# All four 64x64 quarters of the TensorE array in a delta-rule loop

**Trace summary.** One profiled execution on the slowest core, in us unless ns is written; L12 is line 12 of the kernel. 1 busy time (PEld: TensorE's weight loads), 2 busy tenths in 40 slices (PEclk: granted clock), 3 DMA queues, 4 the chain that ended last, 5 costly groups with the idle time before them and its releaser, 6 DMA issues.

```text
span 4421.7 us, 45760 instructions
## 1 busy us (share of the span) xinstructions
PE 4282.6 (97%) x19204; PEld 2247.7 (51%) x19204; DVE 1722.3 (39%) x2821; ACT 846.8 (19%) x1603; POOL 799.8 (18%) x528
## 2 busy tenths in 40 slices
PE   8999999999998999999999999889999999999999
PEld 4458444444444446664444444664489544444444
DVE  4635363333325223332699331453533422222301
ACT  2114130000002113221232211443134200000000
POOL 5212043324200210000263200000000022212310
PEclk9999999999999999999999999999999999999999
DMA  5420001111111110000111120001000121111121
GB/s 194 162 85 1 29 29 43 43 48 38 48 38 70 44 73 13 13 20 29 38 38 38 38 76 31 31 15 60 33 37 4 49 76 38 48 48 38 68 77 45
DMA packets 52572, 215.52 MB, mean 49 GB/s; under 512 B 5857, under 2 KB 7393, under 8 KB 50449
## 3 DMA queue, kind: packets, MB, share of 16 engines
q1 hardware_dynamic: 47808, 168.58, 10.9%
q0 software_dynamic: 4560, 44.02, 2.6%
HBM read 193.71 MB, written 18.87 MB: 48 GB/s over the span
## 4 chain that ended last, share of the span: by engine, by line
PE 90%; DVE 5%; ACT 2%; POOL 1%; issue 1%; DMA 1%; SPq 0%; DVEq 0%; POOLq 0%; ACTq 0%
PE bank L474 31%; PE bank L183 29%; PE bank L2719 4%; PE bank L2537 4%; PE bank L1700 2%; PE bank L1753 2%; PE bank L2730 2%; PE bank L1736 1%; PE bank L1739 1%; PE bank L2480 1%; PE bank L2461 1%; PE bank L1716 1%; PE bank L2660 1%; PE bank L2708 1%; DVE ABC L2994 1%
## 5 line engine op out<-in xcount | busy, mean ns | idle before, releaser
L183 PE MATMUL bank<-H,ring 128*128 128x512 f32 x1920 | 836.4, 596 | 11.4 <-ACT H L371 5.4
L183 PEld LDWEIGHTS bank<-H,ring 128*128 128x128 f32 x1920 | 365.9, 191 | 472.1 <-issue 455.9
L183 PE MATMUL bank<-ABC,ring 128*128 128x512 f32 x1200 | 520.8, 594 | 3.0 <-POOL ABC L1654 2.6
L183 PEld LDWEIGHTS bank<-ABC,ring 128*128 128x128 f32 x1200 | 227.2, 191 | 287.0 <-issue 280.5
L474 PE MATMUL bank<-H,ring 128*128 128x512 f32 x736 | 323.4, 592 | 0.8 <-ACT ABC L1799 0.8
L2067 DVE SCALAR_TENSOR_TENSOR bank<-ABC,params,bank 128x1024 f32<-128x1024 f32 x184 | 237.3, 1290 | 8.0
L474 PEld LDWEIGHTS bank<-H,ring 128*128 128x128 f32 x736 | 139.8, 190 | 177.1 <-issue 177.1
L474 PE MATMUL bank<-H,X 128*128 128x512 f32 x400 | 179.9, 592 | 0.7 <-POOL H L825 0.7
L474 PE MATMUL bank<-X 128*128 128x512 f32 x400 | 179.9, 592 | 0.2 <-POOL X L464 0.2
L2537 PE MATMUL bank<-H 64*64 64x64 f32 x5088 | 168.0, 219 | 9.6 <-DVE H L3126 6.2
L2537 PEld LDWEIGHTS bank<-H 64*64 64x64 f32 x5088 | 158.8, 135 | 14.5 <-DVE H L3126 5.3
(11 more groups left out here) (534 smaller groups left out, 6075.8 us busy)
## 6 DMA issues: line engine op xcount, KB each, us to landing
ABC<-in_ada SPq DMA_DIRECT2D x48, 512.0 KB, 5.4
ring<-in_gu SPq DMA_DIRECT2D x44, 512.0 KB, 4.2
ring<-in_up SPq DMA_DIRECT2D x32, 512.0 KB, 4.1
ring<-in_down SPq DMA_DIRECT2D x32, 512.0 KB, 4.3
ring<-in_conv_in SPq DMA_DIRECT2D x24, 512.0 KB, 4.2
ring<-in_ffn SPq DMA_DIRECT2D x16, 704.0 KB, 4.8
ring<-in_proj SPq DMA_DIRECT2D x16, 512.0 KB, 5.8
ring<-in_mix SPq DMA_DIRECT2D x16, 512.0 KB, 4.4
```

The source lines that it names most:

```text
L183: mm = nc.tensor.matmul(bank[:, 2 * (m % 2) + h, :], ring[:, s % RING, k * P:(k + 1) * P], rhs(k)[:, h * HALF:(h + 1) * HALF], start=(k == ...
```

**Starting point.**

| what | value |
|---|---|
| median of 3 runs | 4432.93 us (4424.25 to 4434.91) |
| the profiled execution's own time | 4423.68 us |
| its span in the trace | 4421.7 us |
| TensorE busy (whole span) | 97% |
| the loop, first to last matmul of `product` | 3231.7 to 3467.9 us |
| mean granted TensorE clock (1 is full speed) | 0.991 |

**Task.**

```python
def wkv7_scan(r, w, k, v, a, b):                 # (B, S, H=8, Dh=64), B=1, S=1024
    def step(state, inp):                        # state (B, H, 64, 64)
        r_t, w_t, k_t, v_t, a_t, b_t = inp
        sa = jnp.einsum('bhij,bhj->bhi', state, a_t)
        state = (state * w_t[:, :, None, :] + sa[..., None] * b_t[:, :, None, :]
                 + v_t[..., None] * k_t[:, :, None, :])
        return state, jnp.einsum('bhij,bhj->bhi', state, r_t)
    ...
    _, y = lax.scan(step, state0, xs)
    return jnp.moveaxis(y, 0, 1)
```

**Modification.** A helper yields the matmuls of a product head pair by head pair. Gram matrices, turns, the products with the values, with the state and with u that come out transposed get `cross=True`: a head that sits in one half of the rows writes its result into the other half. `beside` alternates between the matmuls of two products, a straight one and a crossed one. The loop's order is rearranged to form such couples, one semaphore for the Grams becomes three, one for the turns becomes two, and ScalarE and VectorE follow the new order. The number and shape of all matmuls, masks and copies stay as they are.

The loop's pairs, in the new order, are: `t_ak v` beside `v t_r`; `x3` alone; `a state` beside `state r`; `u` alone; `inv3` alone; `inv_t3` beside `k v`; `x4` beside `b u`; `gram_a` alone; `gram_b` alone; `inv4` and `inv_t4` beside the wide `gram_k`; `x1` beside `out`; `x5` beside `b_turn`; `inv1` beside `k_turn`; `inv_t1`, `inv_t5`, `x2` alone; `inv2` beside `v_turn`; `inv_t2` alone.

```diff
-            def product(b, lhs, rhs, width=L, start=True, stop=True):
+            def head_products(b, lhs, rhs, cross, width=L, start=True, stop=True):
+
                 for q in range(4):
-                    for rows in halves:
-                        mm = nc.tensor.matmul(bank[rows, b, q * width:(q + 1) * width], lhs(q)[rows], rhs(q)[rows],
+                    for e in range(2):
+                        rows, to = halves[e], halves[1 - e if cross else e]
+                        mm = nc.tensor.matmul(bank[to, b, q * width:(q + 1) * width], lhs(q)[rows], rhs(q)[rows],
                                               start=start and (q == 0 or stop), stop=stop, skip_group_check=True)
+                        if e:
+                            yield mm
+
+            def alone(these):
+                for mm in these:
+                    pass
                 return mm
+
+            def beside(these, those):
+                for first, second in zip(these, those):
+                    pass
+                return first, second
...
-                    product(6, whole(t_ak[c % 3]), whole(v_tok3[c % 3]), stop=False)
-                    product(7, whole(v_tok3[c % 3]), lambda q: t_r[c % 3][:, q, L:2 * L], stop=False)
-                    if c:
-                        pe.wait_ge(*rw_dve.after(0, f"state{c - 1}"))
-                    product(6, tokens(a_, c), whole(state), start=False).then_inc(*rw_pe.did(f"x_in{c}"))
-                    product(7, whole(state), tokens(r_, c), start=False, stop=False)
+                    beside(head_products(6, whole(t_ak[c % 3]), whole(v_tok3[c % 3]), False, stop=False),
+                           head_products(7, whole(v_tok3[c % 3]), lambda q: t_r[c % 3][:, q, L:2 * L], True, stop=False)
+                           )[1].then_inc(*rw_pe.did(f"values{c}"))
...
-                    level_x(3, c1, 3)
+                    alone(level_x(3, c1, 3)).then_inc(*rw_pe.did(f"x3_{c1}"))
+                if c >= 0:
+                    if c:
+                        pe.wait_ge(*rw_dve.after(0, f"state{c - 1}"))
+                    pe.wait_ge(*rw_pe.after(0, f"values{c}"))
+                    beside(head_products(6, tokens(a_, c), whole(state), True, start=False),
+                           head_products(7, whole(state), tokens(r_, c), False, start=False, stop=False)
+                           )[0].then_inc(*rw_pe.did(f"x_in{c}"))
...
-                    product(6, whole(inv_t[c % 3]), whole(x_in)).then_inc(*rw_pe.did(f"u{c}"))
+                    alone(head_products(6, whole(inv_t[c % 3]), whole(x_in), False)).then_inc(*rw_pe.did(f"u{c}"))
...
                     pe.wait_ge(*rw_act.after(0, f"inv_t3_{c1}"))
                     pe.wait_ge(*rw_dve.after(0, f"x4_{c1}"))
-                    level_inv(4, c1, 4)
-                    level_inv_t(4, c1, 5)
+                    if c2 < NCH:
+                        for (last, last_t), last_k in zip(zip(level_inv(4, c1, 4), level_inv_t(4, c1, 5)), gram_k):
+                            pass
...
                 if c2 < NCH:
                     pe.wait_ge(*rw_act.after(0, f"inv1_{c2}"))
-                    level_x(2, c2, 2)
-                    if c >= 0:
-                        pe.wait_ge(*rw_act.after(0, f"out{c}"))
-                    turned(4, tokens(b_, c2))
-                    turned(7, tokens(k_, c2)).then_inc(*rw_pe.did(f"bk_turn{c2}"))
+                    alone(level_x(2, c2, 2)).then_inc(*rw_pe.did(f"x2_{c2}"))
                     pe.wait_ge(*rw_act.after(0, f"inv_t1_{c2}"))
                     pe.wait_ge(*rw_dve.after(0, f"x2_{c2}"))
-                    level_inv(2, c2, 1)
-                    level_inv_t(2, c2, 0)
-                    turned(2, tokens(v_, c2)).then_inc(*rw_pe.did(f"v_turn{c2}"))
+                    last, last_v = beside(level_inv(2, c2, 1), turned(2, tokens(v_, c2)))
+                    last.then_inc(*rw_pe.did(f"inv2_{c2}"))
+                    last_v.then_inc(*rw_pe.did(f"v_turn{c2}"))
+                    alone(level_inv_t(2, c2, 0)).then_inc(*rw_pe.did(f"inv_t2_{c2}"))
```

More of the change, by code:

```diff
@@ L2217, in build @@
             rw_pe = steps("rwkv_tensor", rolling(
[3 rows of a table removed]
[4 rows of a table added]
             rw_act = steps("rwkv_scalar", "eye " + rolling(
                 ("x_in", 0), ("u", 0), ("inv3_", 1), ("inv_t3_", 1), ("ident", 2), ("inv4_", 1), ("inv_t4_", 1), ("out", 0),
-                ("inv1_", 2), ("inv_t1_", 2), ("inv_t5_", 1), ("btok", 2), ("ktok", 2), ("inv2_", 2), ("inv_t2_", 2), ("vtok", 2)))
+                ("btok", 2), ("inv1_", 2), ("ktok", 2), ("inv_t1_", 2), ("inv_t5_", 1), ("inv2_", 2), ("vtok", 2), ("inv_t2_", 2)))
             rw_dve = steps("rwkv_vector", rolling(
-                ("x3_", 1), ("sum", 0), ("state", 0), ("x4_", 1), ("inv0_", 2), ("t_ab", 2), ("inv_t0_", 2), ("t_ak", 2),
+                ("x3_", 1), ("x4_", 1), ("sum", 0), ("state", 0), ("inv0_", 2), ("t_ab", 2), ("inv_t0_", 2), ("t_ak", 2),
                 ("t_r", 2), ("x1_", 2), ("x5_", 1), ("x2_", 2)))
@@ L2337, in b3_gpsimd @@
                 nc.gpsimd.tensor_tensor(bonus[:, m, :], bonus[:, m, :], v_[:, m, :], ALU.mult).then_inc(*prep_pool.did(f"bonus{m}"))
-            pool.wait_ge(*rw_pe.after(0, f"bk_turn{NCH - 1}"))
+            pool.wait_ge(*rw_pe.after(0, f"k_turn{NCH - 1}"))
             pool.wait_ge(mix_spilled, 16)
@@ L2550, in level_x @@
             def level_x(n, c, b):
-                product(b, whole(t_ab[c % 2]), whole(inv[c % 2])).then_inc(*rw_pe.did(f"x{n}_{c}"))
+                return head_products(b, whole(t_ab[c % 2]), whole(inv[c % 2]), False)
             def level_inv(n, c, b):
-                product(b, whole(inv_t[c % 3]), whole(x_lev[n])).then_inc(*rw_pe.did(f"inv{n}_{c}"))
+                return head_products(b, whole(inv_t[c % 3]), whole(x_lev[n]), False)
             def level_inv_t(n, c, b):
-                product(b, whole(x_lev[n]), whole(inv_t[c % 3])).then_inc(*rw_pe.did(f"inv_t{n}_{c}"))
+                return head_products(b, whole(x_lev[n]), whole(inv_t[c % 3]), False)
             def turned(b, src):
                 for q in range(4):
-                    for rows in halves:
-                        mm = nc.tensor.matmul(bank[rows, b, q * L:(q + 1) * L], src(q)[rows], ident[rows, rows],
+                    for e in range(2):
+                        rows, to = halves[e], halves[1 - e]
+                        mm = nc.tensor.matmul(bank[to, b, q * L:(q + 1) * L], src(q)[rows], ident[rows, rows],
                                               start=True, stop=True, skip_group_check=True)
-                return mm
+                        if e:
+                            yield mm
             for i in range(-2, NCH):
@@ L2588, in b3_tensor @@
                     pe.wait_ge(*rw_act.after(0, f"x_in{c}"))
-                    product(6, whole(inv_t[c % 3]), whole(x_in)).then_inc(*rw_pe.did(f"u{c}"))
+                    alone(head_products(6, whole(inv_t[c % 3]), whole(x_in), False)).then_inc(*rw_pe.did(f"u{c}"))
                 if 0 <= c1 < NCH:
-                    pe.wait_ge(*rw_act.after(0, f"vtok{c1}"))
+                    pe.wait_ge(*rw_act.after(0, f"inv_t2_{c1}"))
                     pe.wait_ge(*rw_dve.after(0, f"x3_{c1}"))
[L2593 to L2599, removed]
-                    pe.wait_ge(*rw_act.after(0, f"inv3_{c1}"))
-                    level_x(4, c1, 3)
+                    alone(level_inv(3, c1, 4)).then_inc(*rw_pe.did(f"inv3_{c1}"))
+                    if c >= 0:
+                        pe.wait_ge(*rw_act.after(0, f"u{c}"))
+                        keys_values = head_products(6, whole(k_tok[c % 3]), whole(v_tok3[c % 3]), True, stop=False)
+                        beside(level_inv_t(3, c1, 5), keys_values)[0].then_inc(*rw_pe.did(f"inv_t3_{c1}"))
+                    else:
+                        alone(level_inv_t(3, c1, 5)).then_inc(*rw_pe.did(f"inv_t3_{c1}"))
+                    pe.wait_ge(*rw_act.after(0, f"inv3_{c1}"))
+                    if c >= 0:
+                        x4, update = beside(level_x(4, c1, 3), head_products(6, whole(b_tok[c % 3]), whole(u_), True, start=False))
+                        x4.then_inc(*rw_pe.did(f"x4_{c1}"))
+                        update.then_inc(*rw_pe.did(f"state{c}"))
+                    else:
+                        alone(level_x(4, c1, 3)).then_inc(*rw_pe.did(f"x4_{c1}"))
                 if c2 < NCH:
@@ L2604, in b3_tensor @@
                         pe.wait_ge(*rw_act.after(0, f"vtok{c1}"))
-                    product(2, tokens(a_, c2), tokens(b_, c2))
-                    product(0, tokens(b_, c2), queries_and_a(c2), width=2 * L)
-                    product(1, tokens(k_, c2), queries_and_a(c2), width=2 * L).then_inc(*rw_pe.did(f"gram{c2}"))
+                    alone(head_products(2, tokens(a_, c2), tokens(b_, c2), True)).then_inc(*rw_pe.did(f"gram_a{c2}"))
+                    alone(head_products(0, tokens(b_, c2), queries_and_a(c2), True, width=2 * L)).then_inc(*rw_pe.did(f"gram_b{c2}"))
```

(75 more changed lines are left out.)

**Outcome.** About level: a run takes 0.26% less time than it did.

The kernel after takes 4420.07 us (median of 9 runs, 4413.23 to 4424.23), the kernel before 4427.12 us in the 9 runs that stand beside it (4422.36 to 4437.36). These two medians differ by 7.1 us. The ratio on record is 0.9974, with a 95% interval of 0.9965 to 0.9982, faster by a quarter of a per cent or some 11 us; it fits the median of 4432.2 us that the kernel before had in its 14 runs beside the experiments. So the gain is clear of noise, and its size lies between 7 and 12 us.

A forecast was written before the change was run, and what follows sets the result against it. The prediction took small-matmul pace and waits between matmuls to bound the loop. With no overlap gain, 1.7 us of lost cover less about 0.5 us idle gave 1.2 us a step, 18 us over 15 steps: 4448 us, range 4392 to 4462.

The forecast's parts named there:

- What bounds the loop before: In the loop, TensorE is never short of work (49.02 of 50 us); only small-matmul pace and waits can move the time.
- The cost of the new order: In the loop, lost cover for copies of u, x2 and inv_t3's wait: 1.2 us per step, 18 us over 15 steps.
- The third: In each loop step, `inv_t3` waits about 0.3 us for u.
- The four quarters: In the loop's paired products, full overlap would cut a step's matmul work from about 14.0 to 9.4 us; this was doubted.
- The rival: In the loop, quarters run together: 13.1 instead of 14.6 us a step, near 4409 us; faster by over 0.3% had chance 0.37.
- the "twelve" products: In a loop step, twelve of 28 products, counting the wide one as such, stand beside another on the other quarters.

The follow-up runs named there:

- e1: The kernel after with every product straight again, same new order and waits, only two of four quarters used: 4447.47 us, ratio to before 1.0035.
- e2: The kernel after plus three loops of extra 64x64 matmuls that wait for nothing, ahead of its loop: alternated 53.1 us for 1,920 records, straight 28.4 us for 960.
- e5: The kernel after with the 2 MB load of the kept attention output held back until the loop's last matmul is done: 4418.05 us, ratio to before 0.9967.

**Why the prediction was wrong.**

I predicted 4448 us, slower than before; it took 4420.07, faster than the 4427.12 beside it.

**What bounds the loop before.** The claim was that TensorE is never short of work there and that only the pace of small matmuls and the waits between them count. For the kernel before that was right: busy 49.02 of 50 us. For the kernel after it left out a third term, the supply of TensorE's instructions.

**The cost of the new order: right in kind, a little too large.** I put it at 1.2 us a step, 18 us in all, from three copies that no longer had other matmuls to cover them. The kernel with the new order but only straight products took 4447.47 us, 15.1 us more in the loop than before, nearly the 4448 us of the prediction; a step took 15.61 us instead of 14.63, 1.0 more. 13.8 us of the 15.1 are waits of TensorE for copies: 0.63 us a step for the copy of x2 and 0.45 for that of x_in. The third, 0.3 us for the copy of u, does not show as a wait in the steps.

**The four quarters: wrong, and this is the step that failed.** I doubted that products on crossed quarters overlap with straight ones, and the 4448 us have no gain from them. That was my own estimate: no row showed crossed quarters at work, and no run shows a gain of zero. In its place the runs showed 26.0 us in the loop, between e1 and the kernel after. A stream of 64x64 matmuls without waits, alternated two straight, two crossed, settles it. Within a burst the trace shows four records, two straight and two crossed, per 0.058 us: 14.6 ns each beside 29.6 ns for straight ones alone. Nor did matmuls start in program order there: where one loop of matmuls followed another, straight ones of the later loop started at 3250.80, 3250.96 and 3251.07 us, crossed ones of the earlier loop at 3250.90, 3251.00 and 3251.11. I took my doubt for the likeliest case, although no row spoke for it. The loop before has straight products only, so its trace could not decide.

**The rival: right that the quarters run together, its gain too large.** I gave the case that they do 4409 us, 24 us less than before, from 9.4 us of matmul work and 3.8 us of waits, 13.1 us a step. (The 9.4 us hold for eight couples and one group of three; the "twelve" products of the text was a miscount that the sum did not use.) Measured were 13.96 us a step in the steady part. Neither term of the sum came out by itself: the waits for copies that the trace shows are some 23 us in 220, 1.5 us a step, and TensorE is busy for 39.67 of 50 us, 11.1 us a step; a busy stretch includes the 0.2 us by which its last record outlasts its start (the median record is 0.218 us long), and how the rest divides was not separated. A term that was missing is the supply of instructions, 20.6 us in the loop, some 1.3 us a step. A step has 896 of them in its 448 matmul records and their weight loads, beside a few others. Before they were used at 61 per us (896 in 14.63 us), and after at 64 (in 13.96 us). In bursts the four quarters use them at 137 per us (two per 14.6 ns). In a stream of such matmuls that wait for nothing, run ahead of the loop, 16 KB packets of 256 instructions arrived every 3.6 us, 71 per us, and when TensorE had used up the 128 matmul records of one it mostly stood idle for 1.4 to 1.7 us. Why the loop itself gets 64 and not 71 was not tested. In the regular pattern of the stream a packet starts 1.05 to 1.34 us after TensorE has resumed, its record lasts 0.9 to 1.4 us, and the stall ends 1.2 to 1.5 us after that; the three make up the 3.5 to 3.7 us from stall to stall.

**The main cause of the outcome**, then, is a sum of three in the loop. The new order costs 15.1 us, measured alone. The quarters give back 26.0 us against it, measured between the two kernels with the same order, so that 10.9 us are left. And the 26.0 are what stays after 20.6 us of idle time in which TensorE waits for its program; that this time is a wait for instructions is shown by the packets themselves, as each of these 31 waits ends 1.2 to 1.5 us after one has arrived, and by three more products a step on empty quarters, which made the loop 24.3 us longer, 17.5 of it as such waits. That the loop would be the full 20.6 us shorter without such stalls is not shown: some of them hide waits for copies. With 84 of the 896 instructions a step taken out the loop was only 6.4 us shorter, and 15.0 us of stalls remained.

**What to carry to other kernels.**

Before doubling the pace of small matmuls, count instructions: each matmul record here came with a weight load, two instructions, and the stream of e2 got 71 of them per us. By an estimate from these numbers a loop that already uses 61 per us, as the one before did, has some 15% of room by this pace (this one reached 64, 5%), and empty quarters were not free: 96 instructions more a step on them made a step 1.36 us longer. When an order is rearranged to form couples, price the waits that it uncovers by themselves: here they took 15 of the 26 us that the couples brought.

**What the runs showed of the hardware.**

- In e2, straight and crossed 64x64 float32 matmuls in alternation ran at 14.6 ns per record within a burst, straight ones alone at 29.6 ns, blocks of 8 and 8 at 19.3 ns. Straight matmuls of a later loop started 0.1 to 0.3 us ahead of crossed ones of an earlier loop, out of program order.
- A stream without waits (e2) was held to 27.7 ns per record by its instructions: 16 KB every 3.6 us. In five kernels (after, e2 to e5; of e2 the stream alone) all 152 such stalls ended 1.2 to 1.6 us after the end of a packet's transfer. The same stalls reached 3.27 (e2) and 4.00 us (after) while a 2 MB load ran.
- In the trace of the kernel after these stalls have the releaser "issue" (31 of them, 20.6 us) and wander over the program from step to step, which tells them from a wait that the order makes.
